# A chained two-block transformer kernel on one core: the linear attention's values come out of their projection with tokens on partitions

## The chip, the cores and the metric

The kernel runs on one NeuronCore of a Trainium2 chip. The metric is the device time of one execution in microseconds; the figure quoted for a version is the median of its timed runs.

## The reference, cut to what matters

Two blocks work on x, 256 tokens by 2048 features, in float32. The second block begins with one wide projection `proj = h @ w_in`, whose columns are split into the operands of a sliding-window attention (`q_a`, `k_a`, `v_a`), of a gated linear attention with four heads (`q_b`, `k_b`, `v_b`) and of the gates. `v_b` has 2048 columns, 512 for each head.

```python
def _gla_chunked(q, k, v, g):          # v: (B, S, H_B, 512)
    ...
    a = jnp.where(jnp.tril(...), a, 0.0)
    o_intra = jnp.einsum("bnhij,bnjhe->bnihe", a, v)
    ...
        o = jnp.einsum("bihd,bhde->bihe", qn, state)
        state = state * dn[..., None] + jnp.einsum("bjhd,bjhe->bhde", kn, vn)
```

The kernel computes the whole of it for a head as a masked product of scores with values: the values are needed with their tokens on the contracted axis, that is, on partitions.

## The kernel before, in words

Activations are kept with features on partitions and tokens on the free axis, in tiles of 128 features by 256 tokens. `XH` holds the input of a projection split into a high part (columns 0 to 255 of a tile) and a low part (columns 256 to 511). Weights are streamed from memory in units of 512 KB. SyncE issues the load of a unit into one of five `RAW` slots; ScalarE writes its high part `WH` (`act_split`, L529), VectorE its low part `WL` (`dve_split`, L538), into rings of four units. ScalarE may split unit u + 4 only when TensorE has signalled the end of unit u (`unit_done`), and does so at the head of its step for unit u; VectorE follows ScalarE by `hi_ready`, TensorE waits for VectorE by `split_ready`.

The program is a list of `Stage` objects, in the order written in `make_plan`. The kinds that matter:

- A *plain* stage (`pe_stage`) holds a block of weights still and moves the activations. A unit is 4 tiles of 128 rows by 256 columns: 8 times a matmul of `WH` against 512 columns of `XH` (L450) and one of `WL` against 256 columns (L455). Four units make a pair, which fills two of the four `ACC` banks with 2 tiles of output. ScalarE copies the second halves of both banks to `HIGH` (L779), VectorE adds them to the first halves and writes `PR` (L907).
- A *tokens* stage (`pe_token_stage`) holds activations still and moves the weights. A unit is 2 tiles of 128 rows by 512 columns, and 12 matmuls of 512 columns (L400, L401, L402). A pair is a group of 512 output columns for all 256 tokens: one `ACC` bank for tokens 0 to 127 (b = 0), one for tokens 128 to 255 (b = 1). Before the change `mix_out`, `down0` and `down1` are of this kind.

A stage can have other work written *beside* it: after each unit w, `pe_beside`, `act_beside` and `dve_beside` run a piece of an attention head. Beside `q_b`, `k_b`, `v_b0` and `v_b1` (kind "win") it is the window attention, one pair of heads in eight units, eight of them in 64 units. Its steps are: TensorE rotates queries and keys at w = 0 (L1665 to L1668) and VectorE applies the rotation at w = 1; TensorE makes the scores at w = 3 (L1248), VectorE masks them and takes maxima at its w = 3 (L1336, L1339), behind its split of unit w + 4; ScalarE takes exponentials at w = 4 (L1306), VectorE divides (L1365); TensorE transposes the probabilities at w = 6 (L1260) and the values (L1264), ScalarE copies them (L1320, L1322), TensorE multiplies with the values at w = 7 (L1281), VectorE writes the output (L1655).

Beside `og` and `g_a` (kind "gla") it is the linear attention, one head in sixteen units. At w = 6 TensorE transposes the head's values by 8 transposes into both `OU` banks (L1709), then makes the scores (L1714, L1721). ScalarE copies `OU` to `VTOK` (L1780), VectorE masks the scores into `AT`. At w = 9 TensorE multiplies `VTOK` with `AT` (L1730, L1731).

TensorE may start pair p when pair p - 2 has been evacuated (`evacuated`).

Of the kernel before, what the change touches and what calls it, by code (L numbers as in the profile page):

```python
# [11 lines left out]
P = 128  # L12
T = 256
D = 2048
KT = D // P
# [113 lines left out]
    return lambda j, q: view[:, UK * MIXED[q]:UK * MIXED[q] + UK, bass.ds(2 * P * j, 2 * P)]  # L129


def wide_columns(w):

    view = w.rearrange("(k p) n -> p k n", p=P)
    return lambda j, q: view[:, WK * q:WK * q + WK, WIDE * j:WIDE * j + WIDE]


def gate_and_value(w, first):
# [22 lines left out]
def make_plan(d):  # L161

    chunks = [0]

    def split_input(n=4):
        first = chunks[0]
        chunks[0] += n
        return first

    s = []  # L170
    mem_in = []
    for l in range(DEPTH):
        mem_in.append(split_input())
        s.append(Stage(f"mem{l}", columns(d["w_mem_kv"][l], 0), 4, 4, 2, mem_in[l], "plain", MEM_KV[l],
                       rstd=0))
    x_in, y_in = [], []
    for l in range(DEPTH):
        x_in.append(split_input())
        w = d["w_in"][l]
        for name, first, pairs, beside, unit in (  # L180
                ("qkv", D_Q, 10, None, 0), ("heads_a", D_G + 2, 6, "diff", 0),
                ("heads_b", A_X, 6, "diff", 3), ("heads_c", A_C, 6, "mem", 0)):
            s.append(Stage(name.replace("_", str(l)) if beside else f"{name}{l}",
                           columns(w, P * first), 4, pairs, 2, x_in[l], "plain", first,
                           beside=beside, first=unit, layer=l, rstd=1 + l))
        y_in.append(split_input())
        s.append(Stage(f"out{l}", mixed_rows(d["w_out"][l]), 4, 8, 2, y_in[l], "residual", 0,
                       norm=2 + l))
    h2 = split_input(KT)
    w = d["w_in_2"][0]  # L190
    s.append(Stage("q_a", columns(w, 0), 4, 4, 2, h2, "plain", O_A))
    s.append(Stage("gk", columns(w, 5632, P), 4, 1, 1, h2, "gk", 0, tiles=1))
    s.append(Stage("kv_a", columns(w, 1024), 4, 2, 2, h2, "plain", K_A))
    s.append(Stage("q_b", columns(w, 1536), 4, 4, 2, h2, "plain", Q_B, stride=4,
                   beside="win", first=0))
    s.append(Stage("k_b", columns(w, 2560), 4, 4, 2, h2, "plain", K_B, stride=4,
                   beside="win", first=2))
    for half in range(2):
        s.append(Stage(f"v_b{half}", columns(w, 3584 + 8 * P * half), 4, 4, 2, h2, "plain",
                       V_B + 8 * half, beside="win", first=4 + 2 * half))  # L200
    s.append(Stage("og", columns(w, 5648), 4, 8, 4, h2, "plain", OG, beside="gla", first=0))
    s.append(Stage("g_a", columns(w, 7696), 4, 8, 4, h2, "plain", G_A, beside="gla", first=2))
    s.append(Stage("g_b", columns(w, 9744), 4, 8, 2, h2, "plain", G_B))
    oa_in = split_input(2)
    s.append(Stage("branch_a", columns(d["w_branch_attn_2"][0], 0), 2, 8, 2, oa_in, "times", G_A))
    ob_in = split_input()
    s.append(Stage("branch_b", columns(d["w_branch_gla_2"][0], 0), 4, 8, 2, ob_in, "gated_add", G_A))
    m_in = split_input()
    s.append(Stage("mix_out", wide_columns(d["w_out_2"][0]), KT // WK, D // WIDE, 2, m_in,
                   "tokens", 0))  # L210
    f_in = split_input(KT)
    first = 0
    for half, n in enumerate(FF_HALF):
        s.append(Stage(f"up{half}", gate_and_value(d["w_up_2"][0], first), 4, n, 2, f_in, "ffn",
                       first))
        s.append(Stage(f"down{half}", wide_columns(d["w_down_2"][0][first * P:(first + n) * P]),
                       n // WK, D // WIDE, 2, None, "tokens", 0))
        first += n
    unit = pair = token_pairs = 0
    for stage in s:  # L220
        stage.high0 = pair - token_pairs
        unit, pair = stage.place(unit, pair)
        token_pairs += stage.pairs if stage.kind == "tokens" else 0
    by_name = {stage.name: stage for stage in s}
    for name, then, inside in (("mem0", "mem1", 4), ("mem1", "x0", 4), ("out0", "x1", 3),
                               ("g_b", "oa", 2), ("branch_a", "ob", 2), ("branch_b", "m", 3)):
        by_name[name].then, by_name[name].inside = then, inside
    by_name["qkv1"].sums_last = 2
    for l in range(DEPTH):
        by_name[f"heads{l}c"].inside = 3  # L230
    for stage, following in zip(s, s[1:] + [None]):
        stage.next = following
    plan = Plan()
    place_modulation(plan, s, by_name)
    plan.stages, plan.s, plan.mem_in, plan.x_in, plan.y_in = s, by_name, mem_in, x_in, y_in
    plan.h2, plan.oa_in, plan.ob_in, plan.m_in, plan.f_in = h2, oa_in, ob_in, m_in, f_in
    return plan
# [141 lines left out]
def pe_token_stage(pe, k, stage):  # L379

    operand = k.AH if stage.inputs is None else k.XH
    for j in range(stage.pairs):
# [4 lines left out]
        for q in range(stage.per_pair):  # L387
# [7 lines left out]
            for b in range(2):  # L395
# [8 lines left out]
                if b == 0 and q == stage.per_pair - 1:  # L404
                    mm.then_inc(k.half_done, 1)
            mm.then_inc(k.unit_done, 1)
            if stage.name == "down1" and j == 0 and q in (1, 3, 5, 7):
                pe_gain_rows(pe, k, 1, q // 2)

# [142 lines left out]
def act_token_stage(act, k, stage, chain):  # L552

    for j in range(stage.pairs):
        last_pair = j == stage.pairs - 1
        for q in range(stage.per_pair):
            w = j * stage.per_pair + q
            late = stage.name == "mix_out" and last_pair and q == stage.per_pair - 1
            if not late:
                token_split_ahead(act, k, stage, w, act_split)  # L560
            if stage.name == "down1" and j == 0 and q in (2, 4, 6, 8):
                act_gain_rows(act, k, 1, q // 2 - 1)
        if stage.name == "down0":
            continue
        for b in range(2):
            act_token_squares(act, k, stage, j, b)
            if last_pair:
                first = 8 if stage.name == "down1" else 0
                if b == 0:
                    act.wait_ge(k.partial_ready, 1 if first == 0 else 2)  # L570
                act.wait_ge(k.tok_squared, first + 2 * j + b + 1)
                act_row_scale(act, chain, k.TOKS[:, 3 + 4 * b:4 + 4 * b],
                              k.TOKS[:, 8 + b:9 + b], k.TOKS[:, 16 + b:17 + b], k.tok_rstd)


def token_split_ahead(engine, k, stage, w, split):
# [218 lines left out]
def dve_token_stage(dve, k, stage, chain):  # L795

    for j in range(stage.pairs):
        last_pair = j == stage.pairs - 1
        bank = 2 * ((stage.pair0 + j) % 2)
        for q in range(stage.per_pair):  # L800
# [6 lines left out]
                dve_modulation_sums(dve, k, k.plan.mod_adds[unit], chain)  # L807
            for n in k.plan.mod_steps.get(unit, ()):
                dve_modulation(dve, k, n)
            if stage.name != "down0" and last_pair and q == 2:  # L810
                dve_partial_squares(dve, k, stage, chain)
        for b in range(2):
            if b == 0:
                dve.wait_ge(k.half_done, token_groups(k, stage) + j + 1)
            else:
                dve.wait_ge(k.unit_done, stage.unit0 + (j + 1) * stage.per_pair)
            acc = k.ACC[:, bank + b].rearrange("p (f t) -> p f t", f=4)
# [16 lines left out]
                last.then_inc(k.evacuated, 1)  # L834
            elif stage.name == "mix_out":
                last.then_inc(k.half_scaled, 1)


def token_groups(k, stage):

    return 4 * ("mix_out", "down0", "down1").index(stage.name)


def dve_partial_squares(dve, k, stage, chain):
# [857 lines left out]
def pe_linear_step(pe, k, h, w):  # L1702

    if w == 6:

        pe.wait_ge(k.gla_ready, h + 1)
        for e in range(GLA_DV_T):
            for tb in range(2):
                mm = pe.transpose(k.OU[:, tb, e * P:e * P + P],  # L1709
                                  k.PR[:, V_B + 4 * h + e, tb * P:tb * P + P], k.IDENT[:, :])  # L1710

        for c in range(4):
            for d in range(2):
                pe.matmul(gla_scores(k, c, c, 1), k.KMID[:, d, c * CHUNK:c * CHUNK + CHUNK],  # L1714
# [8 lines left out]
                               stop=d == 1)  # L1723
        mm.then_inc(k.gla_turned, 1)
    elif w == 9:
        pe.wait_ge(k.gla_copied, h + 1)
        pe.wait_ge(k.gla_masked, h + 1)
        for e in range(GLA_DV_T):
            out = k.OU[:, e // 2, (e % 2) * T:(e % 2) * T + T]
            pe.matmul(out, k.VTOK[:, 0, e * P:e * P + P], k.AT[:, 0:T], start=True, stop=False)  # L1730
            mm = pe.matmul(out[:, P:T], k.VTOK[:, 1, e * P:e * P + P], k.AT[:, T:T + P],  # L1731
                           start=False, stop=True)
        mm.then_inc(k.gla_out, 1)
    elif w == 13:
        pe.wait_ge(k.gla_presummed, h + 1)
# [30 lines left out]
def act_linear_step(act, k, h, w, chain):  # L1766
# [8 lines left out]
    elif w == 2:  # L1775
        act.wait_ge(k.to_end, h + 1)
        act.activation(k.KEND[:, :, :], k.BREL[:, :, :], ACT.Exp, scale=per).then_inc(k.end_exps, 1)
    elif w == 6:
        act.wait_ge(k.gla_turned, h + 1)
        act.activation(k.VTOK[:, :, :], k.OU[:, :, :], ACT.Copy).then_inc(k.gla_copied, 1)  # L1780
    elif w == 10:
        act.wait_ge(k.gla_out, h + 1)
        act.activation(k.OSQ[:, :, :], k.OU[:, :, :].rearrange("p a (b t) -> p (a b) t", b=2),
# [426 lines left out]
def make_semaphores(nc, k, ctx):  # L2210
# [60 lines left out]
    k.decays_ready = semaphore("decays_ready")  # L2271
    k.gla_ready = semaphore("gla_ready")
    k.gla_turned = semaphore("gla_turned")
    k.gla_copied = semaphore("gla_copied")
    k.gla_masked = semaphore("gla_masked")
    k.gla_out = semaphore("gla_out")
    k.gla_squared = semaphore("gla_squared")
# [48 lines left out]
def place_buffers(nc, k, ctx):  # L2326
# [65 lines left out]
    k.DECAYS[0] = keys.put("DECAY0", [P, GLA_T // 2, T], tile=9)  # L2392
    k.BREL = keys.put("BREL", [P, 2, T], tile=13)
    k.WUP = keys.put("WUP", [GK_RANK, GLA_T * P], tile=8)
    k.VTOK = keys.put("VTOK", [P, 2, 2 * T], tile=5)
    k.OSQ = keys.put("OSQ", [P, 4, T], tile=0)
    k.U = keys.put("U", [P, 2, T + 2], tile=0)
    k.CV = keys.put("CV", [P, 2, T], tile=3)
# [123 lines left out]
```

## Time and profile before

| | |
|---|---|
| median of 3 runs | 2605.98 us (2605.84 to 2607.98) |
| the profiled execution's own time | 2607.3 us |
| its span, first to last instruction | 2605.6 us |
| mean granted TensorE clock over the span | 0.993 |
| busy share: TensorE matmuls, weight loads, VectorE, ScalarE | 98%, 84%, 75%, 50% |
| memory traffic | 213 GB/s over the span |

PE is TensorE's matmuls, PEld its weight loads, DVE VectorE, ACT ScalarE, SP SyncE. L455 is line 455 of the kernel. A busy PE row is a modelled duration and matmuls overlap, so the distance from one start to the next tells what a matmul costs.

### The profile page before, as it was taken

The page shows a single profiled execution, that of the slowest core. Times are in us where ns is not written, and L with a number is a line of the kernel's source. Part 1 is how long each engine was busy: PE and PEld are TensorE (multiplying, and loading weights), DVE is VectorE, ACT ScalarE, POOL GpSimd, SP SyncE. Part 2 cuts the span into 40 slices and gives each one's busy share as a digit, 9 for nine tenths or more (in the row PEclk, how much of TensorE's full clock was granted, in tenths as well). Part 3 has the DMA queues.
Part 4 walks back from the last instruction along what each step waited for, and adds up shares of the span by engine and source line. Part 5 has one row for each costly group of instructions (what it writes and reads, how often), then busy time and mean ns, then how long its engine had stood idle before and what let it go on. Part 6 is the DMA issues. An engine that isn't in the chain of part 4 may idle for free.

```text
span 2605.6 us, 35873 instructions
## 1 busy us (share of the span) xinstructions
PE 2555.4 (98%) x14206; PEld 2191.9 (84%) x14206; DVE 1949.7 (75%) x2782; ACT 1307.3 (50%) x1760; POOL 10.8 (0%) x62
## 2 busy tenths in 40 slices
PE   7999999999999999999999999999999999999998
PEld 6888888888888887888888888888888888888886
DVE  6877666887776688667667776887788887788855
ACT  7544555554455555444544654544544443444443
POOL 0000000000000000000000000000000000000000
PEclk9999999999999999999999999999999999999999
DMA  8697554779755466755567788888476669966664
GB/s 275 219 298 243 154 160 141 229 257 298 238 155 160 140 218 197 242 170 154 153 186 219 226 274 265 267 284 276 138 202 188 187 208 307 289 199 197 196 197 141
DMA packets 542905, 556.67 MB, mean 214 GB/s; under 512 B 17409, under 2 KB 486530, under 8 KB 542610
## 3 DMA queue, kind: packets, MB, share of 16 engines
q1 hardware_dynamic: 542738, 554.38, 68.3%
q8 instruction: 112, 1.84, 0.3%
q14 instruction: 55, 0.45, 0.0%
HBM read 552.22 MB, written 2.10 MB: 213 GB/s over the span
## 4 chain that ended last, share of the span: by engine, by line
PE 88%; DVE 7%; ACT 3%; issue 1%; DMA 0%; DVEq 0%; SPq 0%; ACTq 0%
PE ACC L450 46%; PE ACC L455 23%; PE ACC L400 4%; PE ACC L402 4%; PE ACC L401 4%; DVE WL L538 2%; ACT WH L529 1%; PE OU L1281 1%; ACT PROB L1306 1%; PE SC L1248 1%; PE SC L1260 1%; PE SC L1289 1%; DVE XH L1126 1%; DVE XH L1134 0%; DVE PROB L1365 0%
## 5 line engine op out<-in xcount | busy, mean ns | idle before, releaser
L450 PE MATMUL ACC<-XH,WH 128*128 128x512 f32 x5808 | 1855.3, 401 | 26.3 <-DVE XH L1134 15.2
L529 ACT ACTIVATE WH<-RAW 128x1024 fp32r<-128x1024 f32 (+1 forms) x852 | 898.4, 1058 | 1171.6 <-PE ACC L455 938.6
L538 DVE TENSOR_TENSOR WL<-RAW,WH 128x1024 fp32r<-128x1024 f32 (+1 forms) x852 | 1032.9, 1220 | 573.6 <-ACT WH L529 572.1
L455 PEld LDWEIGHTS ACC<-XH,WL 128*128 128x128 f32 x5808 | 1095.5, 189 | 259.6
L455 PE MATMUL ACC<-XH,WL 128*128 128x256 f32 x5808 | 1145.7, 279 | 0.0
L450 PEld LDWEIGHTS ACC<-XH,WH 128*128 128x128 f32 x5808 | 893.5, 189 | 49.9 <-issue 25.0
L1954 DVE SCALAR_TENSOR_TENSOR RAWMOD<-RAWMOD,CSILU 128x1024 f32<-128x1024 f32 x192 | 234.0, 1219 | 0.5 <-DMA RAWMOD<-in_w_mod_t 0.4
L400 PE MATMUL ACC<-WH,AH 128*128 128x512 f32 x352 | 137.3, 390 | 0.0
L402 PE MATMUL ACC<-WH,AH 128*128 128x512 f32 x352 | 137.0, 389 | 0.0
L401 PE MATMUL ACC<-WL,AH 128*128 128x512 f32 x352 | 137.0, 389 | 0.0
L779 ACT ACTIVATE HIGH<-ACC 128x512 f32<-128x512 f32 (+1 forms) x187 | 99.2, 530 | 1.2 <-PE ACC L455 1.2
L402 PEld LDWEIGHTS ACC<-WH,AH 128*128 128x128 f32 x352 | 66.1, 188 | 13.7
L401 PEld LDWEIGHTS ACC<-WL,AH 128*128 128x128 f32 x352 | 66.1, 188 | 13.6
L400 PEld LDWEIGHTS ACC<-WH,AH 128*128 128x128 f32 x352 | 66.1, 188 | 13.5
L400 PE MATMUL ACC<-WH,XH 128*128 128x512 f32 x128 | 49.9, 390 | 0.8 <-DVE WL L538 0.8
L402 PE MATMUL ACC<-WH,XH 128*128 128x512 f32 x128 | 49.8, 389 | 0.0
L401 PE MATMUL ACC<-WL,XH 128*128 128x512 f32 x128 | 49.8, 389 | 0.0
L902 DVE TENSOR_TENSOR PR<-ACC,HIGH 128x512 f32<-128x512 f32 x64 | 43.8, 684 | 3.4 <-ACT HIGH L779 3.3
L943 DVE SCALAR_TENSOR_TENSOR CV<-U,PARAM,CV 128x256 f32<-128x256 f32 x88 | 42.7, 485 | 3.1
L941 DVE SCALAR_TENSOR_TENSOR CV<-U,PARAM,CV 128x256 f32<-128x256 f32 x88 | 42.7, 485 | 3.1
L1306 ACT ACTIVATE PROB<-PROB,NM 128x256 f32<-128x256 f32 x80 | 39.8, 498 | 5.7 <-DVE NM L1345 4.3
L904 DVE TENSOR_TENSOR PR<-PR,RSTD 128x512 f32<-128x512 f32 x56 | 38.8, 692 | 1.9
(289 smaller groups left out, 1403.9 us busy)
## 6 DMA issues: line engine op xcount, KB each, us to landing
RAW<-in_w_in SPq DMA_DIRECT2D x408, 512.0 KB, 4.5
RAWMOD<-in_w_mod_t SPq DMA_DIRECT2D x192, 512.0 KB, 4.8
RAW<-in_w_up SPq DMA_DIRECT2D x176, 512.0 KB, 4.7
RAW<-in_w_out SPq DMA_DIRECT2D x96, 512.0 KB, 5.1
RAW<-in_w_down SPq DMA_DIRECT2D x88, 512.0 KB, 5.1
RAW<-in_w_mem_kv SPq DMA_DIRECT2D x32, 512.0 KB, 5.9
RAW<-in_w_branch_gla SPq DMA_DIRECT2D x32, 512.0 KB, 5.0
RAW<-in_w_branch_attn SPq DMA_DIRECT2D x16, 512.0 KB, 4.9
```

The costliest lines, as they stand in the source:

```text
L400: pe.matmul(bank, x, high[:, kc], start=tile == 0, stop=False)
L401: pe.matmul(bank, x, low[:, kc], start=False, stop=False)
L402: mm = pe.matmul(bank, operand[:, tile, T + b * P:T + b * P + P], high[:, kc], start=False, stop=tile == WK * stage.per_pair - 1)
L450: return pe.matmul(bank, k.WH[:, w % RING, kc, cols], x, start=tile == 0, stop=False)
L455: return pe.matmul(bank[:, 0:T], k.WL[:, w % RING, kc, cols], x[:, 0:T], start=False, stop=tile == tiles - 1)
L529: act.activation(k.WH[:, slot, :, 0:width], k.RAW[:, r % RAWS, :, 0:width], ACT.Copy).then_inc(k.hi_ready, 1)
L538: dve.tensor_tensor(k.WL[:, slot, :, 0:width], k.RAW[:, k.plan.unit_load[unit] % RAWS, :, 0:width], k.WH[:, slot, :, 0:width].bitcast(F32) ...
L779: act.activation(k.HIGH[:, first:stage.tiles], k.ACC[:, bank + first:bank + stage.tiles, T:2 * T], ACT.Copy).then_inc(k.high_ready, 1)
L902: chain.link(dve.tensor_tensor(dst, low, high, ALU.add))
L941: chain.link(dve.scalar_tensor_tensor(out=cv, in0=u[:, 1:1 + T], scalar=column(taps[1]), in1=cv, op0=ALU.mult, op1=ALU.add))
L1306: last = act.activation(k.PROB[:, g, :], source, ACT.Exp, bias=k.NM[:, g:g + 1], scale=scale, accum_out=k.SM[:, g:g + 1])
L1954: dve.scalar_tensor_tensor(out=raw, in0=raw, scalar=1.0, in1=k.CSILU[:, half * MOD_COLS:(half + 1) * MOD_COLS], op0=ALU.mult, op1=ALU.mult ...
```

## The change

The two value stages become tokens stages. Each keeps its 16 units and its 8 MB of weights, and now has 2 groups of 8 units where it had 4 pairs of 4 units. A unit's weights are 2 tiles of rows by 512 columns. The work beside the stage is the same, called with the same step numbers. The values land in the same tiles of `PR`, now with tokens on partitions: tile e holds tokens 0 to 127 in its first 128 columns, tokens 128 to 255 in its last. ScalarE copies the first bank of a group, VectorE the second, which also waits for ScalarE's copy by the new semaphore `half_copied`. In the linear attention's step 6 the 8 transposes go, and ScalarE's copy to `VTOK`; step 9 reads `PR` in place of `VTOK` and no longer waits for `gla_copied`.

```diff
     for half in range(2):
-        s.append(Stage(f"v_b{half}", columns(w, 3584 + 8 * P * half), 4, 4, 2, h2, "plain",
-                       V_B + 8 * half, beside="win", first=4 + 2 * half))
+        s.append(Stage(f"v_b{half}", wide_columns(w, 3584 + 8 * P * half), KT // WK, 2, 1, h2,
+                       "tokens", V_B + 8 * half, beside="win", first=4 + 2 * half))
...
@@ pe_token_stage
             mm.then_inc(k.unit_done, 1)
+            pe_beside(pe, k, stage, j, q)
...
@@ act_token_stage
+            act_beside(act, k, stage, j, q, chain)
...
+        if stage.beside == "win":
+            act.wait_ge(k.half_done, stage.group0 + j + 1)
+            act.activation(token_rows(k.PR, 0, stage.dst + 4 * j, 4),
+                           token_bank(k, stage, j, 0), ACT.Copy).then_inc(k.half_copied, 1)
             continue
...
@@ dve_token_stage
+            dve_beside(dve, k, stage, j, q, chain)
...
+        if stage.beside == "win":
+            dve.wait_ge(k.unit_done, stage.unit0 + (j + 1) * stage.per_pair)
+            dve.wait_ge(k.half_copied, stage.group0 + j + 1)
+            dve.tensor_copy(token_rows(k.PR, 1, stage.dst + 4 * j, 4),
+                            token_bank(k, stage, j, 1)).then_inc(k.evacuated, 1)
+            continue
...
@@ pe_linear_step, w == 6
         pe.wait_ge(k.gla_ready, h + 1)
-        for e in range(GLA_DV_T):
-            for tb in range(2):
-                mm = pe.transpose(k.OU[:, tb, e * P:e * P + P],
-                                  k.PR[:, V_B + 4 * h + e, tb * P:tb * P + P], k.IDENT[:, :])
@@ w == 9
-        pe.wait_ge(k.gla_copied, h + 1)
         pe.wait_ge(k.gla_masked, h + 1)
         for e in range(GLA_DV_T):
             out = k.OU[:, e // 2, (e % 2) * T:(e % 2) * T + T]
-            pe.matmul(out, k.VTOK[:, 0, e * P:e * P + P], k.AT[:, 0:T], start=True, stop=False)
-            mm = pe.matmul(out[:, P:T], k.VTOK[:, 1, e * P:e * P + P], k.AT[:, T:T + P],
-                           start=False, stop=True)
+            values = k.PR[:, V_B + 4 * h + e, :]
+            pe.matmul(out, values[:, 0:P], k.AT[:, 0:T], start=True, stop=False)
+            mm = pe.matmul(out[:, P:T], values[:, P:T], k.AT[:, T:T + P], start=False, stop=True)
@@ act_linear_step
-    elif w == 6:
-        act.wait_ge(k.gla_turned, h + 1)
-        act.activation(k.VTOK[:, :, :], k.OU[:, :, :], ACT.Copy).then_inc(k.gla_copied, 1)
```

`token_bank` gives bank b of a group's `ACC` pair, seen as 4 tiles of 128 columns. The other hunks give `wide_columns` a first column, number the tokens stages' groups through the whole plan (`group0`), restrict `dve_partial_squares` by name to `mix_out` and `down1` as before, and drop `VTOK`.

## Rows read from the trace of the kernel before

**Rows 1.** The page: the chain that ended last, shares by engine.
```profile
PE 88%; DVE 7%; ACT 3%; issue 1%; DMA 0%; DVEq 0%; SPq 0%; ACTq 0%
```

**Rows 2.** Windows: PE, PEld, DVE, ACT, POOL busy, clock, DMA; v_b1 and g_a.
```profile
1265.00:1320.00 55.00, 54.55 (x320) 45.89 (x319) 36.71 (x61) 26.22 (x44) 0.00 (x0) 1.00 0.52 153
1422.00:1524.00 102.00, 102.00 (x628) 89.11 (x628) 76.47 (x107) 56.68 (x67) 0.00 (x0) 1.00 0.77 244
```

**Rows 3.** Timeline of PE in branch_b, ten plain units apart, nothing beside.
```profile
1697.60 0.63 PE L450 MATMUL ACC<-XH,WH 128*128 128x512 f32 x2
1698.06 0.40 PE L455 MATMUL ACC<-XH,WL 128*128 128x256 f32 x2
...
1725.46 0.62 PE L450 MATMUL ACC<-XH,WH 128*128 128x512 f32 x2
```

**Rows 4.** Timeline of PE in down0, ten tokens units apart, nothing beside.
```profile
2201.81 0.39 PE L400 MATMUL ACC<-WH,AH 128*128 128x512 f32 x1
...
2229.01 0.39 PE L400 MATMUL ACC<-WH,AH 128*128 128x512 f32 x1
```

**Rows 5.** Timeline of PE around w = 6 in og: the transposes, and what follows.
```profile
1348.86 0.40 PE L455 MATMUL ACC<-XH,WL 128*128 128x256 f32 x2
1349.09 1.04 PE L1709 MATMUL OU<-IDENT,PR 128*128 128x128 f32 x8
1350.06 0.73 PE L1714 MATMUL SC<-QMID,KMID 128*64 128x64 f32 x16
```

**Rows 6.** Line L1709 over the whole span: duration ns least, median, most.
```profile
L1709 PE MATMUL OU<-IDENT,PR x32: 272/273/274, 1349.1 to 1501.0; 128*128 128x128 f32 x32
```

**Rows 7.** Chain that ended last, in order of time, through one window unit of v_b1.
```profile
1287.01 1.07 ACT WH L529
1288.10 1.23 DVE WL L538
...
1292.67 1.14 ACT PROB L1306 x5
...
1295.57 1.15 DVE PROB L1365 x4
1296.77 1.09 PE SC L1260 x8
```

**Rows 8.** Timeline of the same head: VectorE's addition; ends of units 6 and 7.
```profile
1292.54 0.68 DVE L907 TENSOR_TENSOR PR<-ACC,HIGH 128x512 f32<-128x512 f32 x1
...
1296.15 0.40 PE L455 MATMUL ACC<-XH,WL 128*128 128x256 f32 x2
...
1300.47 0.40 PE L455 MATMUL ACC<-XH,WL 128*128 128x256 f32 x2
1300.80 0.44 PE L1281 MATMUL OU<-TURNED,VT 128*64 128x256 f32 x2
```

**Rows 9.** Waits of the stretch 1210 to 1320: us in total, times, longest.
```profile
PEld SC L1260 <- DVE PROB L1365: 1.7, 4, 0.4
```

**Rows 10.** Timeline of PE in down1: four transposes after a tokens unit.
```profile
2489.80 0.39 PE L402 MATMUL ACC<-WH,AH 128*128 128x512 f32 x1
2490.03 0.60 PE L674 MATMUL OU<-IDENT,DERIVED 128*128 128x128 f32 x4
...
2491.85 0.39 PE L400 MATMUL ACC<-WH,AH 128*128 128x512 f32 x1
```

**Rows 11.** Timeline of VectorE where a window unit of v_b1 begins.
```profile
1275.90 0.68 DVE L907 TENSOR_TENSOR PR<-ACC,HIGH 128x512 f32<-128x512 f32 x1
...
1278.45 1.23 DVE L538 TENSOR_TENSOR WL<-RAW,WH 128x1024 fp32r<-128x1024 f32 x1 [1.87 <-ACT WH L529]
...
1282.53 1.23 DVE L538 TENSOR_TENSOR WL<-RAW,WH 128x1024 fp32r<-128x1024 f32 x1 [2.26 <-ACT WH L529]
```

**Rows 12.** Issues of weight loads in down0: KB each, us to landing.
```profile
RAW<-in_w_down SPq DMA_DIRECT2D x42, 512.0 KB, 5.6
```

More of the change, by code:

```diff
@@ L129, in mixed_rows, with wide_columns @@
     return lambda j, q: view[:, UK * MIXED[q]:UK * MIXED[q] + UK, bass.ds(2 * P * j, 2 * P)]
-def wide_columns(w):
+def wide_columns(w, first=0):
     view = w.rearrange("(k p) n -> p k n", p=P)
-    return lambda j, q: view[:, WK * q:WK * q + WK, WIDE * j:WIDE * j + WIDE]
+    return lambda j, q: view[:, WK * q:WK * q + WK, first + WIDE * j:first + WIDE * j + WIDE]
 def gate_and_value(w, first):
@@ L220, in make_plan @@
     for stage in s:
-        stage.high0 = pair - token_pairs
+        stage.high0, stage.group0 = pair - token_pairs, token_pairs
         unit, pair = stage.place(unit, pair)
@@ L573, in act_token_stage, with token_bank @@
                               k.TOKS[:, 8 + b:9 + b], k.TOKS[:, 16 + b:17 + b], k.tok_rstd)
+def token_bank(k, stage, j, b):
+    return k.ACC[:, 2 * ((stage.pair0 + j) % 2) + b].rearrange("p (f t) -> p f t", f=4)
 def token_split_ahead(engine, k, stage, w, split):
@@ L809, in dve_token_stage @@
                 dve_modulation(dve, k, n)
-            if stage.name != "down0" and last_pair and q == 2:
+            dve_beside(dve, k, stage, j, q, chain)
+            if stage.name in ("mix_out", "down1") and last_pair and q == 2:
                 dve_partial_squares(dve, k, stage, chain)
+        if stage.beside == "win":
[3 more added lines that the diff above has]
+                            token_bank(k, stage, j, 1)).then_inc(k.evacuated, 1)
+            continue
         for b in range(2):
             if b == 0:
-                dve.wait_ge(k.half_done, token_groups(k, stage) + j + 1)
+                dve.wait_ge(k.half_done, stage.group0 + j + 1)
             else:
@@ L836, in dve_token_stage @@
                 last.then_inc(k.half_scaled, 1)
-def token_groups(k, stage):
-    return 4 * ("mix_out", "down0", "down1").index(stage.name)
 def dve_partial_squares(dve, k, stage, chain):
@@ L2273, in make_semaphores @@
     k.gla_turned = semaphore("gla_turned")
-    k.gla_copied = semaphore("gla_copied")
+    k.half_copied = semaphore("half_copied")
     k.gla_masked = semaphore("gla_masked")
@@ L2394, in place_buffers @@
     k.WUP = keys.put("WUP", [GK_RANK, GLA_T * P], tile=8)
-    k.VTOK = keys.put("VTOK", [P, 2, 2 * T], tile=5)
     k.OSQ = keys.put("OSQ", [P, 4, T], tile=0)
```

## The prediction, made before the changed kernel was seen

> **What bounds the kernel now.** I read the page's chain of waits first: 88% of what set the end is TensorE's own work [rows 1], so a change counts by what it does to TensorE. Then the windows over the stages that the change touches: TensorE is busy for 54.55 of 55.00 us in v_b1 and for all of g_a, at full granted clock, while VectorE and ScalarE are busy for 67% and 48% of v_b1 and memory runs at 153 GB/s [rows 2]. Engine time that comes off VectorE or ScalarE there is worth nothing by itself. The exception is in the waits of the two value stages: TensorE waits for VectorE's `PROB` four times, once for each window unit (eight weight units of work beside a pair of heads) [rows 9]. The chain in order of time tells what that is. At unit 3's end ScalarE splits (1287.01), VectorE splits behind it, masks and takes maxima, ScalarE takes exponentials (1292.67), VectorE divides (1295.57), and TensorE can transpose at 1296.77 [rows 7]. TensorE had issued its last pair of unit 6 at 1296.15 [rows 8]; a transpose follows such a pair by 0.23 us [rows 5], so it was ready at 1296.38 and lost 0.39 us. So between unit 3 and step 6 the window unit goes by this chain, 9.76 us from ScalarE's split to the transpose, and for the other five units by TensorE.
>
> **The units themselves.** Ten plain units with nothing beside take 1725.46 - 1697.60 = 27.86 us, 2.786 each [rows 3]. Ten tokens units take 2229.01 - 2201.81 = 27.20 us, 2.720 each [rows 4]. Both move 6144 columns; a tokens unit does it in 12 matmuls, 0.227 us apart, a plain one in 16. The difference is 0.066 us. v_b0 and v_b1 have 32 units, in four window units of eight. In each, units 4 to 6 lie in the stretch that the chain sets, and what TensorE saves there it waits for at step 6: the wait grows from 0.39 to about 0.6 us. Unit 3 still counts, as its end starts the chain. That leaves 5 units of 8, 20 in all: 20 x 0.066 = 1.32 us.
>
> Against this stands the way back and forth between a tokens unit and a piece of other work. Four transposes after a tokens unit: from the last matmul before them to the seventh after is 2.05 us [rows 10], where seven distances of 0.2267 are 1.59, so the piece costs 0.46. Four transposes alone are 4 x 0.109 = 0.44 (below). So 0.03 us more, for which a plain unit's price isn't in these rows; it lies between 0 and 0.03, and I take the whole. Pieces outside the chain's stretch are the rotation and the values, 2 x 4 x 0.03 = 0.24 us. (The scores start inside it, the transposes are released by it.) The value stages give 1.32 - 0.24 = 1.1 us. Bounds: 0, if the tokens unit's advantage doesn't show with work beside it; and 32 x 0.066 = 2.1, if nothing is lost to the chain.
>
> One rule of the Trainium skill bears on this. "TensorE: Matmul & The Clock Gate", Back-to-back issue gap, puts an isolated matmul's distance at its columns over 2.4 GHz plus 2.5 ns; as an estimate from that page a plain unit would be 8 x (0.2158 + 0.1092) = 2.600 us and a tokens unit 12 x 0.2158 = 2.590, and the twenty units would give 0.2 us in place of 1.3. The rows at full clock have 0.227 where it has 0.216, and go by the form [rows 3, 4], so the rows are followed.
>
> **The transposes.** One head's step 6 begins at 1349.09 with 8 transposes and goes on with the scores at 1350.06 [rows 5]. The eight rows last 1.04 together and the last 0.273 of it [rows 6], so they start (1.04 - 0.273) / 7 = 0.109 us apart, eight are 0.88, and 0.09 is left before the scores. Those go to 64 columns of the array. L1281 does too, and it follows its pair by 0.33 us [rows 8] where the transposes follow theirs by 0.23 [rows 5]: the 0.1 goes with the change of shape and stays when the scores come straight behind the unit. So 0.88 a head, 3.5 us for four; bounds 0.88 and 0.97, 3.5 and 3.9. TensorE shows no wait in these stages, and g_a is full [rows 2]: all of it is on the path. The scores now stand at the place of the transposes, which waited for the same `gla_ready` and weren't held, so they aren't either. Step 9 comes three units later, some 8 us, and reads the same shapes from `PR`; it loses one wait and I price it at nothing. If `AT` were late there it would be TensorE that waited, for VectorE's masking; nothing behind it is nearer than those 8 us.
>
> **Copies.** Eight `HIGH` copies and eight additions of 0.68 us (L907) become four copies on each engine; four `VTOK` copies go. Worth nothing: VectorE is idle a third, ScalarE half of the time [rows 2]. In particular L907 at 1292.54 [rows 8] ran while ScalarE was at its exponentials, whose end VectorE awaited, so it isn't part of the chain. With that cover gone (VectorE the bound) the four removed would be 2.7 us.
>
> **Added waits and moved queues.** The group's evacuation waits at the end of w = 7. On VectorE, behind `half_copied`, stand the split of the next window unit's unit 4, a scan, the next split and the rotation, for which TensorE waits with the scores. Now VectorE ends its addition at 1276.58 and is idle 1.87 us before the first of those splits and 2.26 before the second [rows 11]; ScalarE's copy ahead of its own costs less than a split of 1024 columns, 1.07 [rows 7]. It is hidden, by 4.1 us. TensorE needs a group's banks eight units later, or four at the first pairs of og: no wait. SyncE issues the same 16 loads per stage, 512 KB each, in the same order; of this shape they land in 5.6 us in a busier stretch [rows 12], and five slots are five units of at least 2.7 us. POOL isn't touched.
>
> **Sum.** 3.5 + 1.1 = 4.6 us off. The profiled execution took 2607.3 us around a span of 2605.6, so such a one would be 2602.7 around 2601.0. The median of the runs shown is 2605.98, 1.3 under the profiled one's own time: 2605.98 - 4.6 = 2601.4 us, 0.18% less. A difference of 0.2%, 5.2 us, is about what measuring this kernel can tell from none, and the sum stays just within it.
>
> **Rivals.**
> 1. The chain to step 6 gets shorter, since `HIGH` and L907 no longer stand between its steps. Then up to all 32 units count, 2.1 less 16 x 0.03, and up to the 4 x 0.39 of waits now lost come back: 3.5 + 1.6 = 5.1 at the least, 6.7 at the most; I take 5.6, 2600.4 us. For it: the waits are real [rows 9]. Against: neither instruction lies on the chain. 0.20.
> 2. The tokens unit is no faster between pieces of other work: only the transposes, less 0.24: 3.3 off, 2602.7 us. The page's gap rule above would have nearly this. Against it: the same 12 matmuls keep their distance over ten units of down0 [rows 4]. 0.12.
> 3. A transpose costs what its row lasts, 273 ns [rows 6], not 109: 32 x 0.273 = 8.7, with 1.1 for the units 9.8 off, 2596.2 us. The skill's same page, PE-mode transpose, has about 275 ns in one kernel. The next operation starts 0.97 us after the first of eight [rows 5], so this hardly can be. 0.04.
> 4. Slower. Evacuation once in eight units holds VectorE: the hand-over by `half_copied` delays the split and rotation, and each microsecond beyond the 4.1 of idle time is paid once in each of 4 window units. It eats the gain at 4.6 / 4 = 1.2 beyond, and shows as slower from (4.6 + 5.2) / 4 = 2.5 beyond, a delay of 6.6 us where the two copies are under 1.8: at 7 us of delay, 2605.98 - 4.6 + 4 x 2.9 = 2613. 0.06.
>
> **Numbers.** My forecast has 0.58. Faster by over 0.2% are most of rival 1 (0.18), rival 3, and the forecast's edge (upper bound of the transposes and nothing paid at the pieces is 3.9 + 1.3 = 5.2), 0.06: 0.28. Slower is rival 4: 0.06. The rest 0.66 within. The range leaves out rivals 3 and 4 and the far end of rival 1, and reaches from 3.0 to 6.2 off: 2599.8 to 2603.0 us.
>
> **What the profile after would show.** Units of 2.72 us in v_b; `PROB` waits four times longer by 0.2 us each, if the chain holds, the same or gone by rival 1; the value stages together shorter by 1.1 us; og and g_a by 1.75 us each, with L1714 some 0.33 us behind the unit's last matmul; VectorE idle before both splits at the head of a window unit (rival 4: none). The prediction is wrong if another wait appears in og or g_a, or if pieces between tokens units cost more than 0.03.

## The result, and the profile after

The changed kernel took 2603.4 us (median of 20 runs, 2601.59 to 2604.07), the kernel before 2607.16 us (median of 20, 2605.62 to 2608.55). The ratio is 0.9986, 95% interval 0.9979 to 0.9992: 3.8 us faster, between 2.1 and 5.5. The forecast was 4.6 us less and 2601.4 us, range 2599.8 to 2603.0. The difference lies near it; the time itself lies 0.4 us above the range.

Line numbers moved: L1274 is now the transpose of probabilities (L1260 before), L1295 the product with the values (L1281), L1723 the linear attention's first scores (L1714), L828 VectorE's group copy and L569 ScalarE's.

Here is the page of the changed kernel: busy time, share of the span and instructions by engine. TensorE has 160 matmul records fewer (4 in each of 32 units, and 32 of transposes); the shares of the chain that ended last are those of [rows 1].

```profile
PE 2550.0 (98%) x14046; PEld 2181.0 (84%) x14046; DVE 1947.3 (75%) x2778; ACT 1301.1 (50%) x1752; POOL 10.8 (0%) x62
```

Windows of the changed kernel, with columns as in [rows 2]. They begin some 10 us ahead of v_b1 and g_a, as those of [rows 2] do: v_b1's own first matmul starts at 1274.19 us in the kernel before and at 1273.20 in the changed one. VectorE is busy for 35.94 of 55.00 us in the first window where it was 36.71, and TensorE still sets the pace.

```profile
1263.00:1318.00 55.00, 54.21 (x259) 42.53 (x258) 35.94 (x61) 25.41 (x43) 0.00 (x0) 1.00 0.52 156
1417.00:1518.00 101.00, 101.00 (x617) 88.12 (x616) 77.45 (x109) 54.60 (x66) 0.00 (x0) 1.00 0.77 249
```

Timeline of TensorE in the changed v_b0: from the first row to the second it is twelve matmuls, one unit long; then come the end of unit 6 and the first four of eight transposes.

```profile
1262.87 0.39 PE L400 MATMUL ACC<-WH,XH 128*128 128x512 f32 x1
...
1265.59 0.39 PE L400 MATMUL ACC<-WH,XH 128*128 128x512 f32 x1
...
1267.40 0.39 PE L402 MATMUL ACC<-WH,XH 128*128 128x512 f32 x1
1268.19 0.66 PE L1274 MATMUL SC<-IDENT,PROB 128*128 128x128 f32 x4 [0.40 <-DVE PROB L1379]
```

The twelve take 2.72 us in a stage with work beside it too, as in down0 [rows 4]. A transpose would follow the last matmul by one distance, 0.23; it follows by 0.79, so 0.56 us are lost where it was 0.39.

The chain in order of time through the next window unit of the changed kernel, and the same transposes in the one after it.

```profile
1285.84 1.06 ACT WH L530
1286.93 1.23 DVE WL L539
...
1294.39 1.15 DVE PROB L1379 x4
1295.59 1.09 PE SC L1274 x8
...
1322.99 1.09 PE SC L1274 x8
```

From ScalarE's split to the transposes it is 9.75 us, against 9.76 in [rows 7]. The chain kept its length, and TensorE waits at its end. From one window unit's transposes to the next it is 1322.99 - 1295.59 = 27.40 us. Before the change it was 27.64, from this row of the chain to the last one of [rows 7]:

```profile
1269.13 1.09 PE SC L1260 x8
```

Waits of the changed kernel over its two value stages, 1218 to 1328 us. The first row is of weight loads and answers to [rows 9], the second is of matmuls.

```profile
PEld SC L1274 <- DVE PROB L1379: 3.3, 4, 0.8
...
PE SC L1274 <- DVE PROB L1379: 1.6, 4, 0.4
```

The matmuls' row of the kernel before, over its value stages, 1219 to 1329 us:

```profile
PE SC L1260 <- DVE PROB L1365: 0.9, 4, 0.2
```

The stretch of [rows 9], 1210 to 1320, holds the last window unit of k_b and misses the last of v_b1. Over 1219 to 1329 the kernel before gives the same 1.7 us for the weight loads, so the reading stands.

Timeline of TensorE at step 6 of the linear attention, changed kernel. The scores come 0.33 us after the last pair of the unit, where the transposes stood between [rows 5].

```profile
1347.40 0.40 PE L456 MATMUL ACC<-XH,WL 128*128 128x256 f32 x2
1347.73 0.73 PE L1723 MATMUL SC<-QMID,KMID 128*64 128x64 f32 x16
```

Line view of the scores of the four heads, with the first and the last start: before, then changed. From the first head's first score to the fourth head's last it was 151.6 us and is now 149.0, which is 2.6 less over three heads. The stages have it finer: og and g_a, with two heads each, are 1.75 and 1.76 us shorter, 0.88 a head.

```profile
L1714 PE MATMUL SC<-QMID,KMID x64: 222/222/271, 1350.1 to 1501.7; 128*64 128x64 f32 x64
```
```profile
L1723 PE MATMUL SC<-QMID,KMID x64: 221/222/270, 1347.7 to 1496.7; 128*64 128x64 f32 x64
```

Timeline of VectorE at the head of a window unit, changed kernel, which answers to [rows 11]. Its copy ends at 1275.59, and it is idle before both splits, as forecast for the case in which the evacuation holds nobody.

```profile
1274.91 0.68 DVE L828 COPY PR<-ACC 128x512 f32<-128x512 f32 x1
1277.72 1.23 DVE L539 TENSOR_TENSOR WL<-RAW,WH 128x1024 fp32r<-128x1024 f32 x1 [2.13 <-ACT WH L530]
...
1281.49 1.23 DVE L539 TENSOR_TENSOR WL<-RAW,WH 128x1024 fp32r<-128x1024 f32 x1 [1.94 <-ACT WH L530]
```

### The profile page after: what moved, and what is told of

Same layout as the page of the kernel before. It is cut to its first block, busy times and chain, and to the rows that moved or that the text cites. A ratio compares the mean times of both kernels' runs of the same rounds, so it can differ in the third digit from the quotient of the medians.

```text
span 2600.6 us, 35543 instructions
## 1 busy us (share of the span) xinstructions
PE 2550.0 (98%) x14046; PEld 2181.0 (84%) x14046; DVE 1947.3 (75%) x2778; ACT 1301.1 (50%) x1752; POOL 10.8 (0%) x62
## 4 chain that ended last, share of the span: by engine, by line
PE 88%; DVE 7%; ACT 3%; issue 1%; DMA 0%; DVEq 0%; SPq 0%; ACTq 0%
PE ACC L451 45%; PE ACC L456 22%; PE ACC L400 5%; PE ACC L401 5%; PE ACC L402 5%; DVE WL L539 2%; ACT WH L530 1%; PE OU L1295 1%; PE SC L1262 1%; ACT PROB L1320 1%; PE SC L1274 1%; PE SC L1303 1%; DVE XH L1140 1%; DVE XH L1148 0%; DVE PROB L1379 0%
## 5 line engine op out<-in xcount | busy, mean ns | idle before, releaser
L451 PE MATMUL ACC<-XH,WH 128*128 128x512 f32 x5552 | 1773.9, 401 | 26.2 <-DVE XH L1148 15.2
L456 PEld LDWEIGHTS ACC<-XH,WL 128*128 128x128 f32 x5552 | 1047.8, 189 | 248.2
L456 PE MATMUL ACC<-XH,WL 128*128 128x256 f32 x5552 | 1095.7, 279 | 0.0
L451 PEld LDWEIGHTS ACC<-XH,WH 128*128 128x128 f32 x5552 | 854.5, 190 | 46.8 <-issue 22.3
L1959 DVE SCALAR_TENSOR_TENSOR RAWMOD<-RAWMOD,CSILU 128x1024 f32<-128x1024 f32 x192 | 233.8, 1218 | 0.1
L400 PE MATMUL ACC<-WH,XH 128*128 128x512 f32 x256 | 101.9, 398 | 0.8 <-DVE WL L539 0.8
L401 PE MATMUL ACC<-WL,XH 128*128 128x512 f32 x256 | 99.8, 390 | 0.0
L402 PE MATMUL ACC<-WH,XH 128*128 128x512 f32 x256 | 99.7, 389 | 0.0
L400 PEld LDWEIGHTS ACC<-WH,XH 128*128 128x128 f32 x256 | 48.1, 188 | 13.6 <-issue 4.1
L402 PEld LDWEIGHTS ACC<-WH,XH 128*128 128x128 f32 x256 | 48.1, 188 | 10.3
L401 PEld LDWEIGHTS ACC<-WL,XH 128*128 128x128 f32 x256 | 48.1, 188 | 9.5
L957 DVE SCALAR_TENSOR_TENSOR CV<-U,PARAM,CV 128x256 f32<-128x256 f32 x88 | 42.7, 485 | 3.1
```

The lines of the kernel that those rows point to most:

```text
L400: pe.matmul(bank, x, high[:, kc], start=tile == 0, stop=False)
L401: pe.matmul(bank, x, low[:, kc], start=False, stop=False)
L402: mm = pe.matmul(bank, operand[:, tile, T + b * P:T + b * P + P], high[:, kc], start=False, stop=tile == WK * stage.per_pair - 1)
L451: return pe.matmul(bank, k.WH[:, w % RING, kc, cols], x, start=tile == 0, stop=False)
L456: return pe.matmul(bank[:, 0:T], k.WL[:, w % RING, kc, cols], x[:, 0:T], start=False, stop=tile == tiles - 1)
L957: dve.scalar_tensor_tensor(out=cv, in0=u[:, 0:T], scalar=column(taps[0]), in1=cv, op0=ALU.mult, op1=ALU.add).then_inc(done, 1)
```

## The experiments

Ratios are to the kernel before, run on the same chip beside each. Line numbers shift a little with each edit. The time of a stage is taken from the end of the last matmul of the stage before to the end of its own last.

**One part alone: the tokens units.** The changed kernel with the transposes, the copy and VTOK put back, and step 9 reading VTOK. Its values are turned once too often, so it leaves the linear attention wrong.

```diff
         pe.wait_ge(k.gla_ready, h + 1)
+        for e in range(GLA_DV_T):
+            for tb in range(2):
+                mm = pe.transpose(k.OU[:, tb, e * P:e * P + P], ...)
...
+        act.activation(k.VTOK[:, :, :], k.OU[:, :, :], ACT.Copy).then_inc(k.gla_copied, 1)
```

> One part alone: the value stages are tokens stages as in the change, but the linear attention still turns its values by 8 transposes a head, copies them to VTOK and multiplies VTOK. (Its values are then turned twice, so its result isn't the reference's.) Theory (the units give 5 of 8 per window unit, the chain to step 6 keeps the rest): the two value stages together 1.0 us shorter than before, og and g_a as before, the whole 1.0 us faster. Rival A (the tokens unit isn't faster between other work): 0 in the value stages. Rival B (nothing is lost to the chain): 2.1 less what the pieces cost, 1.6 or more. The chain theory also wants a TensorE wait for PROB in each of the four window units, some 0.17 us longer than before.

2606.56 us against 2607.92, ratio 0.9996 (0.9987 to 1.0005): the time alone can't tell this from nothing. The trace can. Its waits over the value stages are those of the change, and the scores of the linear attention keep their 151.6 us:

```profile
PEld SC L1274 <- DVE PROB L1379: 3.3, 4, 0.8
```
```profile
L1728 PE MATMUL SC<-QMID,KMID x64: 222/222/271, 1348.7 to 1500.3; 128*64 128x64 f32 x64
```

In its trace v_b0 and v_b1 take 54.79 and 54.80 us, against 55.27 and 55.27: 0.95 us less. Neither 0 nor 1.6 and more; both rivals fall.

**The other part alone: no transposes.** The kernel before without the 8 transposes a head and the copy to VTOK, and with step 9 as in the change. The values then have features on partitions, so it too leaves the linear attention wrong.

```diff
-                mm = pe.transpose(k.OU[:, tb, e * P:e * P + P], ...)
...
-        act.activation(k.VTOK[:, :, :], k.OU[:, :, :], ACT.Copy).then_inc(k.gla_copied, 1)
...
-            pe.matmul(out, k.VTOK[:, 0, e * P:e * P + P], k.AT[:, 0:T], start=True, stop=False)
+            pe.matmul(out, values[:, 0:P], k.AT[:, 0:T], start=True, stop=False)
...
```

> The other part alone: plain value stages as before, the 8 transposes a head and the copy to VTOK gone, step 9 reads PR. (Values come with features on partitions, so the linear attention multiplies the wrong axis and its result isn't the reference's.) Theory (a transpose costs its distance of 0.109 us): og and g_a 1.75 us shorter each, 3.5 us in all, value stages as before. Rival (a transpose costs what its row lasts, 0.273): 8.7 us. If something of the change is given back in og or g_a, it is less than 3.5 here too.

2604.03 against 2607.92, ratio 0.9986 (0.9977 to 0.9995), 3.9 us. Its scores:

```profile
L1709 PE MATMUL SC<-QMID,KMID x64: 221/223/271, 1349.4 to 1498.4; 128*64 128x64 f32 x64
```

Again it is 149.0 us. og takes 99.91 us where it took 101.69, g_a 99.11 where it took 100.87: 3.5 us. A transpose costs its 0.109 us of distance, not the 0.273 that its row lasts, which would have been 8.7.

**The chain shortened.** The changed kernel with VectorE's masking and maxima ahead of its split. The cut shows `dve_token_stage`, for v_b0 and v_b1; `dve_stage` has the same move for q_b and k_b.

```diff
+def maxima_first(stage, i, w):
+    return stage.beside == "win" and w == 3
...
+            first = maxima_first(stage, j, q)
+            if first:
+                dve_beside(dve, k, stage, j, q, chain)
             if not late:
                 token_split_ahead(dve, k, stage, w, dve_split)
...
-            dve_beside(dve, k, stage, j, q, chain)
+            if not first:
+                dve_beside(dve, k, stage, j, q, chain)
```

> The changed kernel with one step moved: in all four kinds of window stage VectorE does the masking and the maxima of step 3 ahead of its split of unit w + 4, not behind it. Theory (step 6 waits for the chain ScalarE split, VectorE split, mask, maxima, exponentials, division): the chain starts at the scores' end and is 1.2 us shorter, more than the waits, so TensorE's waits for PROB in the window stages go. Those are 0.39 us in each of four window units of q_b and k_b and 0.56 in each of four in v_b: 3.8 us less than the change, q_b and k_b 0.8 each, v_b0 and v_b1 1.1 each. Rival (the wait is VectorE's or ScalarE's load as such, which the move doesn't lessen): the same waits, no change in time, or a new wait of TensorE for the late WL split of unit 7.

2599.37 against 2607.92, ratio 0.9968 (0.9955 to 0.9980), 8.5 us faster, 4.0 more than the change beside it (below). Timeline of TensorE at the end of unit 6 in a window unit of v_b1:

```profile
1293.41 0.39 PE L402 MATMUL ACC<-WH,XH 128*128 128x512 f32 x1
1293.65 1.03 PE L1287 MATMUL SC<-IDENT,PROB 128*128 128x128 f32 x8
```

The transposes follow at 0.24 us, with no wait, and the view of waits has none for PROB. q_b and k_b are 0.8 us shorter each, v_b0 and v_b1 1.2 each than in the change. It was a queue order, not load: VectorE does the same work. Its profiled execution, 2601.11 us, was the slowest of its five. It has a stretch of low clock in up0, where the change's own has none, and up0 took 1.25 us longer:

```profile
1848.00:1860.00 12.00, 9.96 (x59) 8.52 (x58) 11.40 (x26) 8.77 (x17) 0.00 (x0) 0.86 0.21 62
```

The column after POOL's is the granted clock, as a share of 2.4 GHz.

**The same move in the kernel before**, in its `dve_stage`.

```diff
+                first = maxima_first(stage, i, w)
+                if first:
+                    dve_beside(dve, k, stage, i, w, chain)
                 if not late:
                     split_ahead(dve, k, stage, i, w, last, dve_split)
```

> The kernel before with the same move as the run above: in the window stages VectorE masks and takes maxima ahead of its split of unit w + 4. Theory: the waits of 0.39 us at step 6 go in 8 window units, q_b, k_b, v_b0 and v_b1 each 0.8 us shorter, 3.2 in all. Then the distance from this kernel to the changed one with the same move is what the change gives when the chain keeps nothing: in v_b0 and v_b1 together 32 x 0.066 less some 0.025 at each of 16 pieces, 1.7 us, where with the chain in place it was 0.97; in og and g_a still 3.5. Rival (the chain plays no part in what the tokens units give): the value stages 1.0 us apart here as well.

2604.30 against 2607.78, ratio 0.9988 (0.9979 to 0.9997), 3.5 us; in the trace q_b, k_b and the value stages are 3.4 us shorter together. Starts of the transposes in this kernel, one window unit apart, and then in the changed kernel with the move:

```profile
1266.78 1.04 PE L1269 MATMUL SC<-IDENT,PROB 128*128 128x128 f32 x8
...
1293.98 1.04 PE L1269 MATMUL SC<-IDENT,PROB 128*128 128x128 f32 x8
```
```profile
1266.85 1.03 PE L1287 MATMUL SC<-IDENT,PROB 128*128 128x128 f32 x8
...
1293.65 1.03 PE L1287 MATMUL SC<-IDENT,PROB 128*128 128x128 f32 x8
```

27.20 and 26.80. So the tokens units are worth 0.40 us a window unit without the chain and 27.64 - 27.40 = 0.24 with it: 1.6 and 0.96 for four. This is the direct measure of what the chain kept, 0.64 us of 1.6. Eight units without any change to other work would give 8 x 0.066 = 0.53; the missing 0.13 is what four pieces of other work cost a tokens unit more than a plain one, 0.03 each.

**The copy's cover.** The changed kernel with VectorE's group copy made five times in a row.

```diff
+            for n in range(4):
+                chain.link(dve.tensor_copy(token_rows(k.PR, 1, stage.dst + 4 * j, 4),
+                                           token_bank(k, stage, j, 1)))
```

> The changed kernel, in which VectorE's copy at the end of a group is made five times one after another before the pair counts as evacuated: four more of some 0.72 us each, 2.9 us of delay ahead of its next split, scan and rotation. Theory (4.1 us of idle time cover it): same time as the change, value stages 54.8 us each. Rival (the evacuation was near to holding VectorE): up to 2.9 us more in each of four window units, 11.6 us.

2603.48 against 2607.78, ratio 0.9983 (0.9974 to 0.9992), as the change. Timeline of VectorE: the four added copies, the split behind them, and the next split.

```profile
1275.02 2.86 DVE L829 COPY PR<-ACC 128x512 f32<-128x512 f32 x4
...
1278.52 1.22 DVE L539 TENSOR_TENSOR WL<-RAW,WH 128x1024 fp32r<-128x1024 f32 x1
...
1281.60 1.23 DVE L539 TENSOR_TENSOR WL<-RAW,WH 128x1024 fp32r<-128x1024 f32 x1 [1.26 <-ACT WH L530]
```

The 2.9 us went into idle time: the first split had 2.13 us of it before and has none, the second had 1.94 and has 1.26. The value stages stay at 54.8 each, so rival 4 falls even with VectorE's copy made five times.

**The move in the first block too.** `maxima_first` also for the two-part attention, at its w = 2.

```diff
-    return stage.beside == "win" and w == 3
+    return (stage.beside == "win" and w == 3) or (stage.beside == "diff" and w == 2)
```

> The changed kernel with masking and maxima ahead of the split in the window stages and in the two-part attention's stages of the first block too (12 heads, where TensorE waits for PROB as well). There the piece at step 5 takes 0.91 us beyond a unit and its 6 transposes 0.65, so some 0.25 us a head are wait. Theory: 3 us less than with the window stages alone, the four stages heads_a and heads_b 0.75 shorter each: some 11.4 us faster than before. Rival (the diff heads wait for something else, or the late split of unit 6 holds TensorE): as the run with the window stages alone, or slower.

2594.41 against 2607.78, ratio 0.9949 (0.9937 to 0.9962): 13.4 us faster than before, the fastest of all. Timelines of TensorE, one head of the first block: before, then here, 26.81 us and 26.61.

```profile
247.27 0.66 PE L1260 MATMUL SC<-IDENT,PROB 128*128 128x128 f32 x4
...
274.08 0.66 PE L1260 MATMUL SC<-IDENT,PROB 128*128 128x128 f32 x4
```
```profile
248.01 0.60 PE L1287 MATMUL SC<-IDENT,PROB 128*128 128x128 f32 x4
...
274.62 0.60 PE L1287 MATMUL SC<-IDENT,PROB 128*128 128x128 f32 x4
...
301.22 0.60 PE L1287 MATMUL SC<-IDENT,PROB 128*128 128x128 f32 x4
```

Of the twelve waits for PROB one of 0.3 us is left, in heads_a of the second layer, and the four stages heads_a and heads_b are 2.3 us shorter together, under the 3 expected. With the 4.5 of the change and the 4.1 of the move in the window stages the trace accounts for 10.9 of the 13.4. The rest lies within the interval. The profiled execution also had fewer stretches of low clock than any other: it has none between 410 and 425 us, where the other twelve have one (granted clock 1.00 there, 0.89 in the kernel before). Whether the move does that or chance is open, with one profile.

**The change again.**

> The changed kernel itself beside the kernel before on this chip. Theory (the change takes 4.5 us off: 1.0 in the value stages, 3.5 in og and g_a, and what differs from that in a whole time is scatter between executions in which short stretches at half clock, 1.5 us each, fall or don't fall after waits in the first 1035 us, which the change doesn't touch): 4.5 us faster within the interval, the four stages 4.5 shorter in the trace, the rest of the span differing by multiples of about 1.5 with the count of such stretches. Rival (part of the gain is given back outside those stages): again only 3.8, with the same stage outside them longer than before.

2603.39 against 2607.92, ratio 0.9983 (0.9974 to 0.9991): 4.5 us faster. The four stages are 4.5 us shorter in the trace. Outside them the stages differ between the two profiles of this one kernel by as much as 1.6 us, which the next part is about.

**The level of one kernel.** Four more profiled executions, two of the kernel before and two of the changed one.

> The kernel before, one look. What is open is the level: the median of its first 3 runs was 2605.98, that of 20 runs 2607.16. Theory (scatter of one kernel comes from stretches at 1.2 GHz that fall or don't fall after TensorE's waits in the first 1100 us, some 1.5 us each, and from how late the clock first rises): its span is 2605.6, plus or minus 1.5 for each such stretch more or fewer than the 3.4 us pieces seen in the first profile (eight), with every stage from q_b to down1 as before within 0.1 us. Rival (the level is set by something else, memory or the order of runs): spans that differ at an equal count of stretches, or stages after 1100 us that differ.

> The kernel before, a second look, same expectation: span 2605.6 plus 1.5 times the difference in the count of half-clock stretches, value stages 55.27 each. If where the clock first rises goes with the kernel and not with the execution, it is at 14.7 to 15.1 us in both looks, as in the three profiles of kernels with plain value stages so far, and the stage mem0 takes 59.3 to 59.6; if it goes with the execution, it falls anywhere and mem0 may take up to 60.5.

> The changed kernel, one look. Same theory: span 2600.6 at seven half-clock pieces, 2602.1 at eight, and so on, value stages 54.8 each, og 99.94, g_a 99.11. If the first rise of the clock goes with the execution and not with the kernel, it isn't bound to the 16.4 to 17.2 us of the two profiles so far.

> The changed kernel, a second look, same expectation as the one before it. Both kernels together: spans less 1.5 for each half-clock piece lie 3.5 to 4.5 apart between the kernels, and within 1 us of each other for one kernel.

| execution | its span | q_b to down1 |
|---|---|---|
| before, first profile | 2605.6 | as in the other two |
| before, second and third profile | 2606.9, 2606.5 | the same within 0.1 |
| changed, first profile and again | 2600.6, 2602.1 | the same within 0.1 |
| changed, third and fourth profile | 2601.9, 2601.8 | the same within 0.1 |

The means are 2606.3 and 2601.6, 4.7 apart. Every stage from q_b on, in all seven executions, agrees to 0.1 us with the others of its kernel. All the scatter of these seven lies ahead of 1110 us. Part of it is the clock. Windows of the changed kernel around one of TensorE's waits, and the first matmuls after the wait, in its first profile and then in the run again:

```profile
864.00:876.00 12.00, 9.74 (x54) 8.36 (x53) 3.80 (x4) 7.35 (x8) 0.00 (x0) 1.00 0.43 132
```
```profile
868.95 1.99 PE L1295 MATMUL OU<-TURNED,MV 128*128 128x256 f32 x8 [2.26 <-ACT TURNED L1334]
```
```profile
864.00:876.00 12.00, 9.74 (x46) 8.15 (x45) 2.45 (x2) 6.38 (x7) 0.00 (x0) 0.86 0.44 131
```
```profile
868.48 2.64 PE L1295 MATMUL OU<-TURNED,MV 128*128 128x256 f32 x8 [2.26 <-ACT TURNED L1334]
```

In both TensorE had just stood for 2.26 us for a copy of ScalarE's. In the first the clock stayed at 2.4 GHz, in the second it fell to 1.2 GHz for part of these 12 us: the window has 46 matmuls in place of 54, and the stage took 1.6 us longer (82.51 for 80.92). The two spans are 1.5 apart. Another part is at the very start. The kernel before begins at 1.2 GHz, where two of its L450 matmuls take 1.05 us together, and goes on at 2.4 GHz, where they take 0.63. The change comes at 14.7 us in its first profile and at 16.7 in its second:

```profile
13.77 1.05 PE L450 MATMUL ACC<-XH,WH 128*128 128x512 f32 x2
...
14.93 0.62 PE L450 MATMUL ACC<-XH,WH 128*128 128x512 f32 x2
```
```profile
15.15 1.05 PE L450 MATMUL ACC<-XH,WH 128*128 128x512 f32 x2
...
17.27 0.63 PE L450 MATMUL ACC<-XH,WH 128*128 128x512 f32 x2
```

The first start after a wait in the stage mem1 shows the delay, in the same two profiles:

```profile
60.95 0.70 PE L450 MATMUL ACC<-XH,WH 128*128 128x512 f32 x2 [1.64 <-issue]
```
```profile
61.89 0.70 PE L450 MATMUL ACC<-XH,WH 128*128 128x512 f32 x2 [1.63 <-issue]
```

0.9 us are made by then. So the expectation was half right: these two had the same eight pieces of low clock, counted as in the expectations, and still differ by 1.4 in span, 0.9 at the start and 0.4 in q_a; the count alone doesn't give the span. In the third profile of the kernel before the clock rises at 16.0 us: when it first rises goes with the execution, not with the kernel.

For the changed kernel the count and the time go together: the profile with seven pieces took 2602.6 us, the three with eight 2603.7 to 2604.1. Of the kernel before all three profiles, 2607.3, 2608.2 and 2608.7, have eight and fall in the upper of the two groups of its run times (next section), so that its lower group comes from fewer of them is likely and not shown.

## Why the prediction was wrong, point by point

**The step that failed** is the sum's last line, "2605.98 - 4.6 = 2601.4", and with it the range. The 4.6 holds as far as can be told (4.5 in the trace's stages; 3.8 and 4.5 in the two comparisons of medians); the 2605.98 doesn't. It was the median of three runs, two of which, 2605.84 and 2605.98, lie in the lower of two groups. Of the 20 runs 9 are between 2605.6 and 2606.5 and 11 between 2607.1 and 2608.6, and the median of 20 is 2607.16; in later sets of 27 and 21 runs it is 2607.92 and 2607.78. From 2607.16 the same sum gives 2602.6, inside the range. The profiled execution's own time, 2607.3, stood in the table beside it and was the better base: 2607.3 - 4.6 = 2602.7. The range was made of doubts about the mechanism alone, and none about the level, which moves by 1.5 us from one execution to the next. The remaining 0.8 us, from 2602.6 to 2603.4, doesn't come back in the second comparison, where 4.5 us were gained; it isn't traced to any stage that the change touches.

**The tokens units** were put at 1.1 us and gave 0.95 (0.97 in the change's own trace). Unit time 2.72, five of eight counting, unit 3 among them: as forecast. What was too small is the price of the pieces. I counted two a window unit outside the chain's stretch, rotation and values, and forgot the way back after the transposes at step 6, which lies behind the wait. Three at 0.03 in four window units make 0.36 in place of 0.24, and 1.32 - 0.36 is 0.96. The price of 0.03 is confirmed without the chain (0.13 for four pieces, above); which three pieces count with it is worked out from the order of the steps.

**The chain to step 6** was named with its links and its size, and the wait was to grow from 0.39 to about 0.6: it is 0.56. Rival 1, that the wait shortens because HIGH and L907 are gone, fell, as neither was a link.

**The transposes** were put at 3.5 us and gave 3.5 (rival 3, with 8.7, falls), 0.88 a head, with the 0.1 us of the change of shape kept. **The copies**, the wait for `half_copied` and the loads cost nothing, and the copies' cover was measured: 2.9 us more are hidden.

**Two rules.** Two plain units in a row, 2.786 us each, and two tokens units, 2.720, differ, beside other work too. The Trainium skill's "TensorE: Matmul & The Clock Gate", Back-to-back issue gap, has a formula for an isolated matmul's distance that would have made the forms equal but for 0.01 us, as an estimate; the measurement decides against it. Rival 2 falls too, by the 0.95 us of the tokens units alone. A transpose's row lasts 0.273 us and cost 0.109 in a run of them. The Trainium skill's "TensorE: Matmul & The Clock Gate", PE-mode transpose, has about 275 ns in one kernel, which agrees with the row's length here and not with the cost.

## What to carry to other kernels

A stretch that another engine's chain sets keeps what the bounding engine saves inside it: before pricing a faster unit, count which units lie in such a stretch, and look at what stands at the chain's head. Here a split that nobody needed for another three units stood ahead of the maxima, and moving it was worth 4.0 us, nearly as much as the whole change. When an effect is a few microseconds, take the level from the profiled execution and the spread of runs as well as from a median of three, and let the range hold what one execution differs from another.

## What the runs showed of the hardware that I had not expected

After the same wait of TensorE for 2.26 us the clock fell to 1.2 GHz in one execution and not in another of the same kernel, and the stage took 1.6 us longer. At the start it rose between 14.7 and 16.7 us in three executions of one kernel. And 12 matmuls of 512 columns cost 2.720 us where 8 of 512 and 8 of 256 cost 2.786 for the same columns, but the tokens form pays 0.03 us more at each change to other work and back, with either at full clock.
